# A trunk layer on one core: order of the last expert group, the split of h by halves, a thirteenth buffer, and the token gate's place

### What does this kernel compute?

```python
h = layer_norm(DEEPNORM_ALPHA * x + merged @ w_o, ln1_g, ln1_b)
moe = hierarchical_moe(h, w_gr, b_gr, w_er, b_er, w_g, w_u, w_d)
ple = jax.nn.sigmoid(h @ w_pg) * (p @ w_pp)
x_new = layer_norm(DEEPNORM_ALPHA * h + moe + ple, ln2_g, ln2_b)
# hierarchical_moe:
hid = jax.nn.silu(jnp.einsum('md,edf->mef', tok, w_g)) * jnp.einsum('md,edf->mef', tok, w_u)
hid = hid * combine[:, :, None].astype(hid.dtype)
out = jnp.einsum('mef,efd->md', hid, w_d)
```

### What was edited?

The third and fourth block of the token gate move from groups 6 and 7 to groups 4 and 6. A thirteenth weight buffer, used once, lies where the samples' `h` was. `h` of the prompt is normalized and split by halves of its features, its low part first by quarters, and the two exponentials of the router come after the third gather. In the last round `turn` of group 8 comes ahead of the down products of group 7, whose scatter is put between its two pieces, and group 8 is added to the sums by VectorE except for its last block.

```diff
-EXTRA = 2
-FILLERS = (40, 20)
+EXTRA = 3
+FILLERS = (40, 16)
-PLE_AT = {1: 0, 2: 1, 6: 2, 7: 3}
+PLE_AT = {1: 0, 2: 1, 4: 2, 6: 3}
-FIRST_GATHER = {0: (0, 1, 2, 3), 1: (4, 5), 2: (6, 7), 3: ()}
+FIRST_GATHER = {0: (0, 1, 2), 1: (3, 4, 5), 2: (6, 7), 3: ()}
...
-        [R_Z + 8192 * (q + 1) for q in range(EXTRA)])]
+        [R_Z + 8192, R_Z + 16384, R_AR + 16384])]
...
+    lastT = at("lastT", masks_at, [P, 2, 128])
...
+        def early_part(rnd, g, nb):
+
+            return (rnd, nb) == (0, 0) and g >= len(PLANS[0]) - 2 or (rnd, g, nb) == (0, len(PLANS[0]) - 2, 2)
...
-                if rnd == 0 and blk == 0 and u % 4 == 0:
-                    pe.wait_ge(split_done, 3 + u // 2)
+                if rnd == 0 and blk == 0 and u in (0, 2, 4):
+                    pe.wait_ge(split_done, 3 + u)
...
+            def last_sums(g):
+
+                cs = slice(3 * 512, 4 * 512)
+                pe.wait_ge(out_low, 4 * g + 2)
+                ring[:] = [0, 1] + ring
+                for tt, (t0, tn) in enumerate(TOK):
+                    late.append(side(("sc", 0, g, 3, tt)))
+                    stored(("sc", 0, g - 1, 3, tt))
+                    mm(late[tt][0:tn, :], ident[0:tn, 0:tn], atok[0:tn, tt, cs], True, False)
...
             def last_scatter(g, nb):
...
+                if nb < 3:
+                    scatter(0, g, nb)
+                    return
+                banks = late
...
-                        for nb in range(*pieces(rnd, g)[h - 1]):
+                        for nb in ((0, 1), (0,), (1, 2))[h if hold else 0]:
                             after(nb)
+                        if hold and h == 2:
+                            last_sums(g)
...
+                    if (rnd, g) == (0, groups - 1):
+                        turn(rnd, g)
+                        ring.append(4)
+                        down(rnd, g - 1, lambda nb: scatter(rnd, groups - 2, nb))
+                        down(rnd, g, lambda nb: last_scatter(groups - 1, nb), hold=True)
+                        return
...
+                elif c == RM + 2:
+                    sp.wait_ge(split_done, 1)
...
-            for tt in range(3):
+            for tt in (2, 1, 0):
+                if tt == 0:
+                    pool.wait_ge(ht_mul, 4)
                 nc.gpsimd.memset(atok[:, tt, :], 0.0).then_inc(zeroed, 1)
...
                 for tt in range(2):
-                    act.wait_ge(norm_act, 2 + tt)
+                    x = htok[:, tt, 1024 * half:1024 * (half + 1)]
+                    nc.scalar.activation(x, x, ACT.Identity, bias=nmr[:, tt:tt + 1],
+                                         scale=rstd[:, tt:tt + 1]).then_inc(norm_act, 1)
+                for tt in range(2):
+                    act.wait_ge(norm_act, 2 + 2 * half + tt)
                     nc.scalar.activation(hH[:, tt, ks], by_k(htok[:, tt, :])[:, ks], ACT.Copy).then_inc(h_high, 1)
...
                     gather(rnd, 0, u)
+                    if (rnd, u) == (0, 2):
+                        exponentials()
...
-                for half in range(2):
-                    ks = slice(8 * half, 8 * half + 8)
+                for n, ks in enumerate((slice(0, 4), slice(4, 8), slice(8, 16))):
...
             def last_give_back(g):
                 store(0, g, 0)
                 store(0, g, 1)
+                scatter(0, g, 0)
                 last_statistics(g, 0)
+                store(0, g, 2)
+                scatter(0, g, 1)
+                scatter(0, g, 2)
                 last_statistics(g, 1)
-                store(0, g, 2)
+                store(0, g, 3)
                 last_statistics(g, 2)
-                store(0, g, 3)
                 last_statistics(g, 3)
```

More of the change, by code:

```diff
@@ L53 @@
 TOK = [(0, 128), (128, 128), (256, 8)]
-NORM_ORDER = (2, 0, 1)
 LEVELS = [1, 2, 4, 8, 16, 32, 64]
@@ L279, in build @@
     diag = at("diag", sigtmp_at, [P, 2, NT])
-    spread_ln = at("spread_ln", R_AR + 16384, [P, 2, NT])
+    spread_ln = at("spread_ln", R_Z + 5888, [P, 2, NT])
     small_at = [router_at]
@@ L382, in build @@
         norm_act = sem("normalized")
+        part_down = sem("first_block_of_piece_summed")
         w_gained, diag_ready = sem("router_weights_scaled"), sem("diagonals_ready")
@@ L519, in down_done, with late_down_done @@
             eng.wait_ge(m_used, m_at["d", rnd, g, h, len(PLANS[rnd][g]) - 1] + 1)
+        def early_part(rnd, g, nb):
+            return (rnd, nb) == (0, 0) and g >= len(PLANS[0]) - 2 or (rnd, g, nb) == (0, len(PLANS[0]) - 2, 2)
+        def late_down_done(eng, g, nb):
+            last = len(PLANS[0]) - 1
+            if early_part(0, g, nb):
+                eng.wait_ge(part_down, {(last - 1, 0): 1, (last - 1, 2): 2, (last, 0): 3}[g, nb])
+            else:
+                down_done(eng, 0, g, nb)
         def group_before(rnd, g):
@@ L1052, in scatter @@
                     mm(b[0:tn, :], SelT[:, g % 2, t0:t0 + tn], outl[:, nb % 2, :], False, True).then_inc(misc_ready, 1)
-            def last_scatter(g, nb):
[L1056 to L1063, removed]
+            late = []
+            def last_sums(g):
[6 more added lines that the diff above has]
+                    mm(late[tt][0:tn, :], ident[0:tn, 0:tn], atok[0:tn, tt, cs], True, False)
+            def last_scatter(g, nb):
+                if nb < 3:
+                    scatter(0, g, nb)
+                    return
+                banks = late
                 pe.wait_ge(out_low, 4 * g + nb + 1)
@@ L1101, in gate_up, with down @@
                     between(s)
-            def down(rnd, g, after=None):
+            def down(rnd, g, after=None, hold=False):
                 ne = len(PLANS[rnd][g])
@@ L1120, in down @@
                                 at_ = (j * (n1 - n0) + nb - n0) * 512
-                                last = mm(bank[nb][rows, :], hidT[:, j, rows],
+                                last = mm(bank[nb][rows, :], (lastT if hold else hidT)[:, j, rows],
                                           mslot[lane(slot[i])][:, at_:at_ + 512], j == 0, j == 1)
@@ L1124, in down @@
                                     last.then_inc(m_used, 1)
+                        if early_part(rnd, g, nb):
+                            last.then_inc(part_down, 1)
+                downs[0] += 1
                 if after is not None:
-                    for nb in range(*pieces(rnd, g)[-1]):
+                    for nb in range(3 if hold else 2, 4):
                         after(nb)
-                downs[0] += 1
             def turn(rnd, g):
@@ L1178, in expert_round @@
                     scatter(rnd, groups - 2, nb)
[L1179 to L1182, removed]
+                down(rnd, groups - 1, lambda nb: scatter(rnd, groups - 1, nb))
             def norm_rows(again):
@@ L1206, in _ @@
             with pe.If(more > 0):
+                ring[:] = [5, 6, 7]
+                for b in (0, 1, 4):
+                    pe.wait_ge(misc_read[b], uses[b])
                 for rnd in range(1, len(PLANS)):
@@ L1427, in _ @@
             pool.wait_ge(flag_ready, 1)
-            pool.wait_ge(m_used, RM + EXTRA)
-            for tt in range(3):
+            pool.wait_ge(m_used, RM + 2)
+            for tt in (2, 1, 0):
+                if tt == 0:
+                    pool.wait_ge(ht_mul, 4)
                 nc.gpsimd.memset(atok[:, tt, :], 0.0).then_inc(zeroed, 1)
@@ L1608, in _ @@
                     act.wait_ge(ln_nmr, 1)
[L1609 to L1617, removed]
+                    nc.scalar.activation(htok[0:NB, 2, :], htok[0:NB, 2, :], ACT.Identity, bias=nmr[0:NB, 2:3],
+                                         scale=rstd[0:NB, 2:3]).then_inc(norm_act, 1)
+                    act.wait_ge(norm_act, 1)
+                    act.wait_ge(zeroed, 1)
+                    nc.scalar.activation(hS[0:NB], by_k(htok[0:NB, 2, :]), ACT.Copy).then_inc(h_high, 1)
             for half in range(2):
@@ L1621, in _, with exponentials @@
                 for tt in range(2):
-                    act.wait_ge(norm_act, 2 + tt)
+                    x = htok[:, tt, 1024 * half:1024 * (half + 1)]
[3 more added lines that the diff above has]
+                    act.wait_ge(norm_act, 2 + 2 * half + tt)
                     nc.scalar.activation(hH[:, tt, ks], by_k(htok[:, tt, :])[:, ks], ACT.Copy).then_inc(h_high, 1)
[L1624 to L1627, removed]
             act.wait_ge(ln_ld, 64)
+            def exponentials():
+                act.wait_ge(gm_neg, 1)
+                nc.scalar.activation(gex[:, :, :], gex[:, :, :], ACT.Exp).then_inc(r_exp, 1)
+                act.wait_ge(e_diff, 1)
+                nc.scalar.activation(rsm[:, :, 1], rsm[:, :, 0], ACT.Exp).then_inc(r_exp2, 1)
             def features():
@@ L1670, in store @@
                 for nb in range(4):
-                    down_done(act, rnd, g, nb)
+                    if rnd == 0:
+                        late_down_done(act, g, nb)
+                    else:
+                        down_done(act, rnd, g, nb)
                     if nb >= 2:
@@ L1685, in copy_sums @@
```

(21 more changed lines are left out.)

### What did one profiled run look like?

The page is one execution under the profiler, slowest core; times in us unless marked ns, Lnnn a source line. Parts: engine busy times, 40 slices in busy tenths (PEclk is TensorE's granted clock), DMA queues, the critical chain, the costliest instruction groups (busy, mean ns, idle before and its releaser), DMA issues.

```text
span 1425.0 us, 21600 instructions
## 1 busy us (share of the span) xinstructions
PE 1322.2 (93%) x9003; PEld 1024.5 (72%) x9003; DVE 751.5 (53%) x1243; ACT 380.5 (27%) x560; POOL 100.2 (7%) x116
## 2 busy tenths in 40 slices
PE   7999999999999999999999999989798799998775
PEld 5999999998788888799999984746453256574321
DVE  3789899998775484465674474012133122211235
ACT  3433333330111111353343363210121120211112
POOL 3740000000100100100100001000000000002000
PEclk9999999999999999999999999999999999999897
DMA  8444444444433634555654669999999999999992
GB/s 249 151 149 150 147 148 148 153 152 139 140 130 124 211 107 129 174 185 179 188 178 149 241 232 353 402 388 403 408 409 409 409 379 402 407 381 332 407 347 75
DMA packets 141342, 351.36 MB, mean 247 GB/s; under 512 B 21104, under 2 KB 22752, under 8 KB 141240
## 3 DMA queue, kind: packets, MB, share of 16 engines
q1 hardware_dynamic: 137432, 339.43, 65.5%
q0 software_dynamic: 3808, 10.50, 2.3%
HBM read 342.65 MB, written 7.18 MB: 245 GB/s over the span
## 4 chain that ended last, share of the span: by engine, by line
PE 72%; DVE 13%; DMA 8%; issue 3%; ACT 2%; SPq 1%; POOL 0%; DVEq 0%; ACTq 0%
PE bank L570 69%; DMA mslot<-in_w_exp_up 5%; DMA mslot<-in_w_exp_down 3%; DVE lo L1791 2%; DVE wA L1960 2%; SPq L1299 1%; ACT hi L1467 1%; PE bank L585 1%; DVE xpair L1966 1%; DVE atok L2622 1%; DVE wB L1967 1%; DVE xpair L1969 1%; DVE wA L1979 1%; DVE wB L1979 1%; DMA out<-Sf 0%
## 5 line engine op out<-in xcount | busy, mean ns | idle before, releaser
L1791 DVE TENSOR_TENSOR lo<-raw,hi 128x2048 fp32r<-128x2048 f32 x79 | 185.8, 2353 | 109.6 <-ACT hi L1467 109.2
L1467 ACT ACTIVATE hi<-raw 128x2048 fp32r<-128x2048 f32 x79 | 151.2, 1914 | 251.2 <-PE bank L570 251.2
L570 PE MATMUL bank<-XH,hi 128*128 128x264 f32 x704 | 205.5, 292 | 10.2 <-DVE lo L1791 6.0
L570 PE MATMUL bank<-XT,raw 128*128 128x264 f32 x896 | 212.5, 391 | 0.8 <-ACT GA L1564 0.8
L570 PE MATMUL bank<-XL,hi 128*128 128x264 f32 x704 | 201.1, 286 | 0.0
L570 PE MATMUL bank<-XH,lo 128*128 128x264 f32 x704 | 200.1, 284 | 0.0
L570 PEld LDWEIGHTS bank<-XT,raw 128*128 128x128 f32 x896 | 167.4, 191 | 32.1 <-issue 4.1
L570 PE MATMUL bank<-mslot,Xg 128*32 128x512 f32 (+1 forms) x1024 | 144.4, 652 | 27.5 <-DMA mslot<-in_w_exp_up 27.5
L570 PEld LDWEIGHTS bank<-XH,hi 128*128 128x128 f32 x704 | 133.5, 190 | 17.1 <-issue 8.7
L570 PEld LDWEIGHTS bank<-XL,hi 128*128 128x128 f32 x704 | 133.7, 190 | 0.0
L570 PEld LDWEIGHTS bank<-XH,lo 128*128 128x128 f32 x704 | 133.3, 189 | 0.0
(11 more groups left out here) (437 smaller groups left out, 2122.2 us busy)
## 6 DMA issues: line engine op xcount, KB each, us to landing
raw<-in_w_in SPq DMA_DIRECT2D x72, 1024.0 KB, 5.1
mslot<-in_w_exp_gate SPq DMA_DIRECT2D x128, 512.0 KB, 10.3
mslot<-in_w_exp_up SPq DMA_DIRECT2D x128, 512.0 KB, 12.1
mslot<-in_w_exp_down SPq DMA_DIRECT2D x60, 1024.0 KB, 14.2
raw<-in_w_out SPq DMA_DIRECT2D x16, 1024.0 KB, 5.0
mslot<-in_w_ple_gate SPq DMA_DIRECT2D x16, 1024.0 KB, 14.4
raw<-in_w_branch_b SPq DMA_DIRECT2D x8, 1024.0 KB, 5.1
raw<-in_w_branch_a SPq DMA_DIRECT2D x8, 1024.0 KB, 5.1
```

The costliest lines, as they stand in the source:

```text
L570: return nc.tensor.matmul(out, w, x, start=start, stop=stop)
L1467: nc.scalar.activation(hi[:, s % RH, :], raw[:, n % RD, :], ACT.Copy).then_inc(hi_done, 1)
L1791: v.tensor_tensor(lo[:, n % RD, :], raw[:, n % RD, :], hi[:, s % RH, :].bitcast(F32), ALU.subtract).then_inc(lo_done, 1)
```

### How long did it take before?

| what | before |
|---|---|
| median of 3 runs (lowest to highest) | 1435.45 us (1430.12 to 1437.5) |
| profiled execution, its own time | 1426.83 us |
| span of the profile | 1425.0 us |
| TensorE matmul busy | 1322.2 us (93%) |
| VectorE busy, ScalarE busy | 751.5 us (53%), 380.5 us (27%) |
| bytes moved, mean rate | 351.36 MB, 247 GB/s |
| token gate's products, TensorE busy, four blocks | 116.6 us, 512 matmuls |

### What was expected?

The prediction took the expert stage to be bound by the weight stream, near 410 GB/s. Start 4, gate 5 and tail 10 us sum to 19 us, so 1435 becomes 1416 us, between 1406 and 1427.

### Faster or slower?

Faster: a run takes 1.1% less time than it did.

| what | before | after |
|---|---|---|
| median of 4 runs (lowest to highest) | 1433.87 us (1430.12 to 1437.5) | 1417.21 us (1414.47 to 1420.81) |
| profiled execution, its own time; its span | 1426.83 us; 1425.0 us | 1414.47 us; 1412.7 us |
| VectorE busy, ScalarE busy | 751.5 us, 380.5 us | 756.8 us, 376.9 us |
| TensorE matmul busy | 1322.2 us | 1310.7 us |

The ratio of after to before is 0.9891, with a 95% interval from 0.9858 to 0.9925: 15.6 us less, between 10.8 and 20.4. The two profiled executions differ by 12.3 us.

What follows compares the result with a forecast made beforehand.

Steps and rivals of the forecast that it cites:

- The start's term: Start of the expert stage: one more 1 MB buffer fills 2.6 us, first freed buffer some 2 us earlier; about 4 us.
- the tail's term: After the weight stream's end: group 8 starts near 1377 and its sums overlap with its pieces; 10 us saved.
- the gate's term: Token gate's block moved to group 4: group 7 no longer holds buffers back, against 6.5 us of stream lost; 5 us saved.
- In group 4 TensorE waits for weights, so the block fits there: Group 4: a token gate block costing TensorE 29 us is taken to fit into its waits for weights.
- strongest way to slower: Groups 4 to 6: 29 us not hidden, TensorE behind, ten buffers full, stream stalls; 20 us lost, tail unhidden, 1441 us.
- premise of 8 us with dry DMA engines: Start of the expert stage: of SyncE's 22.2 us without issues, 835.4 to 857.6, the DMA engines are dry for 8.

### Why the time was forecast rightly, and which terms weren't

The forecast was 1416 us, 19 us less than before: 4 us at the start of the expert stage, 5 us from the token gate's new place and 10 us at the tail, behind the end of the weight stream. 1417.2 us was measured, 15.6 us less than before by the ratio. The start's and the tail's terms were right in mechanism and about right in size; the gate's term failed. That the total still came within 1.2 us is partly luck: the kernel before came out at 1433.9 us instead of the 1435 that the sum began with, and the start brought as much as forecast or more.

**The tail is the main cause, and its term was right.** The forecast said that group 8, the last one, would start some 5 us earlier and that its sums would overlap with its pieces, 10 us together. With the last group's edits alone the kernel before became 10.3 us faster (ratio 0.9928, interval 0.9912 to 0.9945); with them undone the kernel after kept only 3.1 us of its 15.6. Both halves show in the traces. From group 8's hidden product (the product on VectorE that gives the group's hidden block) to its first down product it takes 24.1 us instead of 29.9, because group 7's first two scatters and the transpose now lie in the time in which TensorE waits for weights. From there to the end of the last norm's statistics it takes 20.7 us instead of 26.6. There, the pass that brought a block's old sums into TensorE (`atok,ident`, 2.8 to 2.9 us between a block's down products and its scatter) is left out for three of four blocks, and VectorE adds instead. With the old order put back, the first stretch was 29.3 us again and the second 20.7; with the old sums put back, they were 24.9 and 28.2, of which 1.7 us are a first piece at a lower clock. Without these 1.7 the two halves are 5.2 and 6.6 us, together 11.8, and the tail became 11.7 us shorter. The run times agree more loosely: 5.0 us were lost with the old order and 12 with the old sums by the ratios (2.6 and 9.5 by the medians), each give or take 5 or 6.

**The gate's term failed at its step "In group 4 TensorE waits for weights, so the block fits there".** The forecast gave the block 29 us of TensorE and didn't hold them against the waits. In the kernel before, TensorE waited for weights for 1.9 and 6.6 us within the slices of group 4 and the down products behind them, 8.4 us in all; an earlier wait of 5.3 us lies ahead of the block's place and is still there after the change, at 5.7. The block's products took 29.2 us there, and 16 more of the same block (`pT`) 3.7. So TensorE fell behind: from group 3's hidden product to group 5's 111.8 us passed instead of 88.9, and from group 5's to group 8's 168.7 instead of 188.9. The move took 20.2 us of TensorE's time out of one place and put 22.9 into another. Meanwhile the stream fell to 242 and 331 GB/s in two stretches of 20 us: 12.0 us lost at 410 GB/s, against 9.2 us in the two stretches that it replaces. With the gate put back in groups 6 and 7 the kernel took 1414.4 us, no slower than after the change. With three quarters of that block's matmuls left out and all its loads kept, the fall was gone group 8's hidden product came 10.4 us sooner after group 0's, and the kernel took 1411.0 us. So it was TensorE's work that kept the buffers from being freed. This is the mechanism that the forecast named as its strongest way to slower; it happened, at a cost about equal to the stall that was saved, and not at 20 us. (The 1441 us that the forecast gave for that case come out only as 1435 + 20 - 4 - 10, with the tail's gain kept, although it speaks of a tail hidden by nothing.)

The Trainium skill's page "Perfetto Trace Analysis", section "Optimization Strategy", says that consistent bubbles, the same gap repeating on the engine that should be saturated, can mean that there isn't enough SBUF or PSUM for the next tile. The trace agrees in part, for the DMA engines: in the 20 us in which their share falls to 0.66 TensorE is busy throughout and the next loads wait for its buffers; it is one gap of some 40 us, not a repeating one. The same page, section "Roofline", says that on trn2 a core running alone is bounded by its 16 DMA engines, at about 435 GB/s. The trace agrees as far as it goes: 408 to 410 GB/s in the full stretches, at a DMA share of 1.03.

**The start's term was about right.** It was 2.6 us for one more buffer and about 2 for an earlier first release. The profiles show both: a load is issued at 844.5 us, in the former silence of the weight stream, the first release comes 2.0 us earlier, and between 840 and 860 us the stream ran at 241 GB/s instead of 150, worth 4.4 us at 410 GB/s. The forecast's premise of 8 us with dry DMA engines was too low: by their shares (0.33, 0.02 and 0.20 in the three stretches of 5 us from 845 to 860) it was some 12 us before, and with 0.87, 0.06 and 0.60 some 7 after. From group 0's hidden product to group 3's the six profiles with the new start take 191 to 193 us, the two without it 194.9 and 198.5. By the run times the new start brings about 6 us, give or take 3: with the gate as before, start and last group together bring 16.8 us, and the last group alone 10.3. Which of its parts brings more wasn't tried, and no kernel was run with the start alone.

**Where the gain lies in the two profiled executions.** The kernel after is 3.3 us ahead at group 3's hidden product and only 0.6 us ahead at group 8's; the last norm's statistics end 12.4 us earlier. So in this pair 11.8 us arise in the last group, and the start's gain is nearly gone before it. That this loss is the gate's isn't shown: with the gate put back, groups 3 to 8 took 280.0 us, against 280.5 after the change and 277.8 before.

### What carries over to other kernels?

Before a block of work is moved to a place where an engine waits, hold its length against the sum of the waits that lie within its new place; what is longer comes back as a stall of whoever waits for that engine's buffers. Behind the end of a stream, count the passes that each block makes in series through each engine: a pass moved to an engine that idles there (here the addition of the old sums, from TensorE to VectorE, for three of four blocks) shortens that chain, though by less than its length: three passes of 2.9 us left out made it 6 to 7 us shorter. Work that needs no new data belongs in the wait between two pieces of a load, not behind the last of them.

### What was not expected of the hardware?

- Group 8's first 32 down matmuls took 3.64 us after waits of 1.56 and 3.17 us for weights, but 5.26, 5.34 and 6.53 us after waits of 3.28 to 3.31 us. The mean granted clock was 1.00 (2.4 GHz) in the first two of these and 0.69, 0.68 and 0.55 in the other three, so a good part or nearly all of the piece ran at the level of 1.2 GHz. The wait just ahead doesn't decide it alone: group 7's first piece took 6.54 us at 0.55 after a wait of only 1.09 us with the last group's edits alone, and 5.53 us at 0.65 after none with the gate put back. A piece in this part of the kernel so took up to 2.9 us longer than at the full clock.
